# Expert sums of one block and the sample rows as diagonal products on TensorE

**Profile.** One profiled execution on the slowest core, in us unless ns is written; L12 is line 12 of the kernel. 1 busy time (PEld: TensorE's weight loads), 2 busy tenths in 40 slices (PEclk: granted clock), 3 DMA queues, 4 the chain that ended last, 5 costly groups with the idle time before them and its releaser, 6 DMA issues. The chain is left out here.

```text
span 1356.8 us, 15805 instructions
## 1 busy us (share of the span) xinstructions
PE 1163.1 (86%) x6118; PEld 675.3 (50%) x6118; DVE 528.9 (39%) x965; ACT 270.2 (20%) x500; POOL 160.0 (12%) x213
## 2 busy tenths in 40 slices
PE   5999997977998888489999887799999589988880
PEld 5776763543343333278888754355545333433330
DVE  2699994124332221410110244267711343322216
ACT  3121225220000000310110133166622200000003
POOL 1400010001221110200000100022200011211102
PEclk9999998987998898689999988789999889998995
DMA  7413106237999999532524169550054569999985
GB/s 207 99 32 121 65 0 246 107 148 309 418 419 420 421 421 385 211 125 93 186 63 156 69 223 324 197 179 0 0 223 185 216 246 418 418 421 421 420 341 207
DMA packets 97792, 310.88 MB, mean 229 GB/s; under 512 B 22034, under 2 KB 52498, under 8 KB 73128
## 3 DMA queue, kind: packets, MB, share of 16 engines
q1 hardware_dynamic: 87206, 287.41, 55.0%
q0 software_dynamic: 9216, 17.85, 3.5%
q10 hardware_dynamic: 1298, 4.62, 0.9%
HBM read 295.56 MB, written 29.02 MB: 239 GB/s over the span
## 5 line engine op out<-in xcount | busy, mean ns | idle before, releaser
L1769 PE MATMUL psum<-arena 128*64 128x512 f32 x1024 | 248.6, 642 | 45.5 <-DMA arena<-moe_w_up 40.5
L1769 PEld LDWEIGHTS psum<-arena 128*64 128x64 f32 x1024 | 82.0, 147 | 186.9 <-issue 180.7
L511 PE MATMUL psum<-arena 128*128 128x272 f32 x512 | 119.5, 397 | 3.3 <-PEq L146 3.3
L1341 PE MATMUL psum<-arena 128*128 128x272 f32 x512 | 121.0, 398 | 1.6 <-DVE arena L1551 1.0
L1783 PE MATMUL psum<-arena 128*64 128x512 f32 x512 | 116.9, 598 | 1.4 <-DVE arena L2159 1.4
L1603 DVE SCALAR_TENSOR_TENSOR arena<-arena,vec 128x512 f32<-128x512 f32 x169 | 113.3, 743 | 0.0
L2153 DVE TENSOR_TENSOR arena<-arena,psum 128x256 f32<-128x256 f32 x32 | 13.5, 421 | 255.2 <-ACT arena L2015 255.2
L511 PEld LDWEIGHTS psum<-arena 128*128 128x128 f32 x512 | 98.2, 192 | 24.0 <-issue 3.5
L1341 PEld LDWEIGHTS psum<-arena 128*128 128x128 f32 x512 | 97.8, 192 | 23.5 <-issue 2.9
L2015 ACT ACTIVATE arena<-psum 128x256 f32<-128x256 f32 x32 | 12.3, 384 | 324.2 <-PE psum L1769 324.2
L1804 POOL DMA_INDIRECT rows_out<-arena x32 | 50.2, 1568 | 152.0 <-DVE arena L2138 148.3
(11 more groups left out here) (271 smaller groups left out, 1360.3 us busy)
## 6 DMA issues: line engine op xcount, KB each, us to landing
arena<-moe_w_gate SPq DMA_DIRECT2D x64, 1024.0 KB, 22.0
arena<-moe_w_up SPq DMA_DIRECT2D x64, 1024.0 KB, 24.7
arena<-moe_w_down SPq DMA_DIRECT2D x64, 1024.0 KB, 28.5
arena<-cache_k SPq DMA_DIRECT2D x32, 512.0 KB, 5.0
arena<-cache_v SPq DMA_DIRECT2D x32, 512.0 KB, 5.0
arena<-sb_w_qkv SPq DMA_DIRECT2D x12, 1024.0 KB, 6.1
arena<-conv_w_pw SPq DMA_DIRECT2D x16, 512.0 KB, 5.5
arena<-rows_out SPq DMA_DIRECT2D x8, 1024.0 KB, 8.4
```

Of the source, the lines that this page charges most:

```text
L511: last = mm(K.ps[bank + n][:, 0:HALF], w[:, k, h * P:(h + 1) * P], HT[:, k, n * HALF:(n + 1) * HALF], start=(k == 0), stop=(k == KT - 1))
L1341: last = mm(K.ps[2 * h + n][:, 0:HALF], K.c_w[ct % 3][:, k, h, :], HT[:, k, n * HALF:(n + 1) * HALF], start=(k == 0), stop=(k == KT - 1))
L1769: last = mm(out[half[q], :].rearrange("t (m f) -> t m f", m=2), xe[:, k, half[q]], w[:, :, k, :], start=(k == 0), stop=(k == KT - 1))
```

**Timings so far.**

| what | value |
|---|---|
| time, median of 3 runs | 1358.97 us (1358.54 to 1360.64) |
| profiled execution | 1358.72 us, its span 1356.8 us |
| busy share of the span | PE 86%, DVE 39%, ACT 20%, POOL 12% |
| L1127 PE MATMUL 128x512 f32, operands of 128x128 | 128 in 56.4 us |
| L1135 PE MATMUL 128x256 f32, operands of 128x32 at four column groups | 64 in 3.7 us |
| L2009 and L2015 ACT copies from PSUM, 128x512 and 128x256 | 598 and 384 ns |
| layer 0: first product of the next stage | at 586.48 us |
| layer 1: start of the last DVE row scaling (L2237), and its length | 1352.47 us, 1.28 us |

**Reference program.**

```python
for i in range(DEPTH):
    hp = rmsnorm(yp, norm_mix[i])
    hs = rmsnorm(ys, norm_mix[i])
    ...                                   # mixer
    yp = yp + mp
    ys = ys + ms
    yp = yp + hier_moe(rmsnorm(yp, norm_ffn[i]), *mw)   # two experts of 32 for each row
    ys = ys + hier_moe(rmsnorm(ys, norm_ffn[i]), *mw)
yp = rmsnorm(yp, norm_final)
ys = rmsnorm(ys, norm_final)
```

**Patch.** In `stage_ffn`, in both layers, the sums of block 0 and of the sample rows are made by TensorE: ScalarE makes four diagonals beforehand (the weights of the two experts on the diagonal, for block 0 and for the sample rows), TensorE adds up diagonal times first result, diagonal times second result and identity times `X` in PSUM, and ScalarE copies the sums back into `X`: four copies of 32x256 for the sample rows, two of 128x512 for block 0. VectorE keeps the sums of blocks 1, 2 and 3. GpSimd's operations go; the sample rows' scaling in layer 1 is now one VectorE operation. The order of the blocks behind the sums was 0, 1, sample, 2, 3 and is now sample, 1, 0, 2, 3.

```diff
-    mix = V_MIX + 1
+    mixers = [K.region(A_IN + 4 * FG + P * j, P) for j in range(2)]
+    mixers_s = [K.region(A_IN + 4 * FG + 2 * P + NS * j, NS) for j in range(2)]
+    mix, GW, TURN = V_MIX + 1, P // 4, (LAST, 1, 0, 2, 3)
...
-                for b in (0, 1, LAST, 2, 3):
-                    if b == LAST:
-                        sp.wait_ge(t["row_s"], 1)
-                        sp.dma_start(d["y_sample"].rearrange("s t c -> (s t) c"), Y[b][0:NS, 0, :]).then_inc(t["stored"], 16)
-                    else:
-                        sp.wait_ge(t["row"], b + 1)
-                        sp.dma_start(d["y_prompt"][0, b * P:(b + 1) * P, :], Y[b][:, 0, :]).then_inc(t["stored"], 16)
+                for i, b in enumerate(TURN):
+                    sp.wait_ge(t["row"], i + 1)
+                    dst = d["y_sample"].rearrange("s t c -> (s t) c") if b == LAST else d["y_prompt"][0, b * P:(b + 1) * P, :]
+                    sp.dma_start(dst, Y[b][0:ROWS[b], 0, :]).then_inc(t["stored"], 16)
...
+            pe.wait_ge(s["ya"], PAIRS)
+            pe.wait_ge(s["yv"], PAIRS)
+            pe.wait_ge(t["mixers"], 1)
+            pe.wait_ge(s_back[LAST], 16)
+            terms = ((mixers_s[0], Y[LAST][0:NS, 0, :]), (mixers_s[1], Y[LAST][0:NS, 1, :]), (K.ident[:, 0:NS], K.X[0:NS, LAST, :]))
+            for i, (w, x) in enumerate(terms):
+                for j in range(4):
+                    last = mm(K.ps[6][GW * j:GW * (j + 1), 0:2 * P], w[0:NS], x[:, 2 * P * j:2 * P * (j + 1)], start=(i == 0), stop=(i == 2))
+            last.then_inc(t["mixed_s"], 1)
+            pe.wait_ge(s_back[0], 16)
+            for n in range(2):
+                cols = slice(512 * n, 512 * (n + 1))
+                mm(K.ps[4 + n][:], mixers[0], Y[0][:, 0, cols], start=True, stop=False)
+                mm(K.ps[4 + n][:], mixers[1], Y[0][:, 1, cols], start=False, stop=False)
+                mm(K.ps[4 + n][:], K.ident[:], K.X[:, 0, cols], start=False, stop=True).then_inc(t["mixed"], 1)
             if layer == 0:
-                for i, b in enumerate((0, 1, LAST, 2, 3)):
+                for i, b in enumerate(TURN):
                     r = ROWS[b]
                     pe.wait_ge(t["diag"], i + 1)
...
-            x = K.X[0:NS, LAST, :]
-            for j in range(2):
-                pool.wait_ge(t["weighted_s"], j + 1)
-                nc.gpsimd.tensor_tensor(x, Y[LAST][0:NS, j, :], x, ALU.add).then_inc(t["added_s"], 1)
-                pool.wait_ge(t["added_s"], j + 1)
-            if layer == 1:
-                pool.wait_ge(t["scaled_s"], 1)
-                pool.wait_ge(t["gain"], 16)
-                nc.gpsimd.tensor_tensor(Y[LAST][0:NS, 0, :], Y[LAST][0:NS, 1, :], final_gain[0:NS], ALU.mult).then_inc(t["row_s"], 1)
...
+            for j in range(2):
+                a.activation(mixers_s[j][0:NS], K.ident[0:NS, 0:NS], ACT.Copy, scale=K.wts[0:NS, LAST, j:j + 1])
+                last = a.activation(mixers[j], K.ident[:], ACT.Copy, scale=K.wts[:, 0, j:j + 1])
+            last.then_inc(t["mixers"], 1)
+
+            def copied_s():
+                act.wait_ge(t["mixed_s"], 1)
+                for j in range(4):
+                    last = a.activation(K.X[0:NS, LAST, 2 * P * j:2 * P * (j + 1)], K.ps[6][GW * j:GW * (j + 1), 0:2 * P], ACT.Copy)
+                last.then_inc(t["copied_s"], 1)
+
+            def copied():
+                for n in range(2):
+                    act.wait_ge(t["mixed"], n + 1)
+                    a.activation(K.X[:, 0, 512 * n:512 * (n + 1)], K.ps[4 + n][:], ACT.Copy).then_inc(t["copied"], 1)
+
+            def squared(i):
+                b = TURN[i]
+                r = ROWS[b]
+                if b == LAST:
+                    act.wait_ge(t["copied_s"], 1)
+                elif b == 0:
+                    act.wait_ge(t["copied"], 2)
+                else:
+                    act.wait_ge(t["added"], 2 * b)
+                a.activation(squares[b][0:r], K.X[0:r, b, :], ACT.Square, accum_out=K.ss[0:r, b:b + 1]).then_inc(t["square"], 1)
+                act.wait_ge(t["square"], i + 1)
+                a.activation(K.rstd[0:r, b:b + 1], K.ss[0:r, b:b + 1], ACT.Sqrt, bias=K.eps[0:r], scale=1.0 / D).then_inc(t["root"], 1)
...
-            act.wait_ge(s_back[LAST], 16)
-            for j in range(2):
-                a.activation(Y[LAST][0:NS, j, :], Y[LAST][0:NS, j, :], ACT.Copy, scale=K.wts[0:NS, LAST, j:j + 1]).then_inc(t["weighted_s"], 1)
+            copied_s()
             squared(0)
             squared(1)
-            squared_s()
+            copied()
             squared(2)
-            if layer == 1:
-                act.wait_ge(t["rs_s"], 1)
-                a.activation(Y[LAST][0:NS, 1, :], K.X[0:NS, LAST, :], ACT.Copy, scale=K.rstd[0:NS, LAST:NB]).then_inc(t["scaled_s"], 1)
+            squared(3)
+            squared(4)
             if layer == 0:
                 half_out(0)
-            squared(3)
-            if layer == 0:
                 half_out(1)
...
-                    dve.wait_ge(t["added"], 2 * b + j + 1)
-
-            def root(b):
-                dve.wait_ge(t["root"], b + 1)
-                v.reciprocal(K.rstd[:, b:b + 1], K.rstd[:, b:b + 1]).then_inc(t["rs"], 1)
...
+                    dve.wait_ge(t["added"], 2 * b + j - 1)
+
+            def root(i):
+                b = TURN[i]
+                dve.wait_ge(t["root"], i + 1)
+                v.reciprocal(K.rstd[0:ROWS[b], b:b + 1], K.rstd[0:ROWS[b], b:b + 1]).then_inc(t["rs"], 1)
+                dve.wait_ge(t["rs"], i + 1)
...
+            def row_out(i):
+                b = TURN[i]
+                r = ROWS[b]
+                if i == 0:
-                v.scalar_tensor_tensor(out=Y[b][:, 0, :], in0=K.X[:, b, :], scalar=K.rstd[:, b:b + 1], in1=final_gain, op0=ALU.mult, op1=ALU.mult).then_inc(t["row"], 1)
+                v.scalar_tensor_tensor(out=Y[b][0:r, 0, :], in0=K.X[0:r, b, :], scalar=K.rstd[0:r, b:b + 1], in1=final_gain[0:r], op0=ALU.mult, op1=ALU.mult).then_inc(t["row"], 1)
+
+            added(1)
             if layer == 0:
-                added(0)
-                added(1)
                 root(0)
-                diagonal(0, 0)
+                diagonal(0)
                 added(2)
                 root(1)
-                diagonal(1, 1)
-                root_s()
-                diagonal(2, LAST)
+                diagonal(1)
                 added(3)
-                dve.wait_ge(t["turned"], 3)
+                dve.wait_ge(t["turned"], 1)
                 v.tensor_tensor(HT[:, :, SEQ:TOK], small_t, K.vec[:, :, mix:mix + 1].to_broadcast([P, KT, NS]), ALU.mult).then_inc(t["out_s"], 1)
                 root(2)
-                diagonal(3, 2)
+                diagonal(2)
+                root(3)
+                diagonal(3)
                 half_out(0)
-                root(3)
-                diagonal(4, 3)
+                root(4)
+                diagonal(4)
                 half_out(1)
             else:
-                added(0)
-                added(1)
+                added(2)
                 root(0)
                 row_out(0)
-                added(2)
-                root(1)
-                row_out(1)
-                root_s()
                 added(3)
-                root(2)
-                row_out(2)
-                root(3)
-                row_out(3)
+                for i in range(1, NB):
+                    root(i)
+                    row_out(i)
```

More of the change, by code:

```diff
@@ L1697, in stage_ffn @@
         "oh", "idx", "ix", "xt", "xe", "gu", "silu", "h", "ht", "hT", "y", "ya", "yv")}
-    t = {n: K.sem(L + "tail_" + n) for n in ("gain", "added", "added_s", "square", "square_s", "root", "root_s", "rs", "rs_s", "diag", "turned", "out_s", "row", "row_s", "weighted_s", "scaled_s", "stored")}
+    t = {n: K.sem(L + "tail_" + n) for n in ("gain", "mixers", "mixed_s", "mixed", "copied_s", "copied", "added", "square", "root", "rs", "diag", "turned", "out_s", "row", "stored")}
     o = {n: K.sem(L + "over_" + n) for n in ("oh", "idx", "ix", "gather", "xt", "xe", "gu", "silu", "h", "ht", "hT", "y", "ya", "yv", "store", "sent", "w", "chain")}
@@ L2045, in half_out @@
             def half_out(i):
-                act.wait_ge(t["turned"], 5 if i else 2)
+                act.wait_ge(t["turned"], 5 if i else 3)
                 for k in range(KT // 2):
                     a.activation(HT[:, k, 2 * P * i:2 * P * (i + 1)], halves[i][:, k, :], ACT.Copy, scale=K.vec[:, k, mix:mix + 1])
-            act.wait_ge(s_back[LAST], 16)
-            for j in range(2):
-                a.activation(Y[LAST][0:NS, j, :], Y[LAST][0:NS, j, :], ACT.Copy, scale=K.wts[0:NS, LAST, j:j + 1]).then_inc(t["weighted_s"], 1)
+            copied_s()
@@ L2223, in diagonal @@
-            def diagonal(i, b):
+                    dve.wait_ge(t["added"], 2 * b + j - 1)
[4 more added lines that the diff above has]
+                dve.wait_ge(t["rs"], i + 1)
+            def diagonal(i):
+                b = TURN[i]
+                r = ROWS[b]
                 if i >= 2:
```

(9 more changed lines are left out.)

**After the run.** Run time went down by 0.64%.

| | before | after |
|---|---|---|
| time, median of 7 runs | 1359.94 us (1357.73 to 1365.65) | 1351.06 us (1347.32 to 1353.59) |
| ratio | | 0.9936, 95% interval 0.9917 to 0.9955 |
| profiled execution, its span | 1358.72 us, 1356.8 us | 1348.17 us, 1346.2 us |
| layer 0's end: start of the last pair's copy on VectorE to the last copy out on ScalarE | 549.28 to 584.76, 35.48 us | 547.92 to 577.74, 29.82 us |
| layer 1's end: start of that copy to the end of the span | 1321.83 to 1356.8, 34.97 us | 1315.22 to 1346.2, 30.98 us |

The change made the kernel faster by 0.64%, 8.7 us by the ratio. The two profiled executions differ by 10.6 us: 1.36 us arose before layer 0's end began, 5.66 us in that end, -0.41 us between the ends (586.48 to 1321.83 before, 579.46 to 1315.22 after), and 3.99 us in layer 1's end. So 9.65 us come from where the change acts.

The account below looks back on a forecast made before the run. VectorE's sums were taken to bound both layers' ends. Gains of 3.7 us in layer 1 and 3.2 in layer 0 sum to 6.9, taken as 6.6, giving 1352.4 us, range 1349.8 to 1356.2.

Parts of the forecast that it names:

- GpSimd costs VectorE about 5 us in layer 1: Layer 1's end: GpSimd beside VectorE's sums makes four take 8.08 us and a later pair 4.69, costing about 5 us.
- The load back sets VectorE's start, and its work then ends layer 1: Layer 1's end: VectorE starts near 1334.8 with block 1, works 15 us, ends its last scaling near 1350.0 instead of 1353.75.
- The gain in layer 1: Layer 1's end: VectorE's last scaling ends earlier, a gain of about 3.7 us.
- The row scaling that the change adds: Layer 1's end: one row scaling added to VectorE's work, at 1.28 us.
- Taking block 0's two sums (2.6 us) off VectorE: Layer 1's end: the change takes block 0's two sums, 2.6 us, from VectorE.
- The price of block 0's products: Layer 1's end: six TensorE products, 0.44 us each at full clock, take 5.3 us at half and stay beside VectorE's path.
- Layer 0's gain: Layer 0's end: three blocks' turning at 2.7 us each follows the sums; copies end near 581.5, a gain of 3.2 us.
- The end of the sums: Layer 0's end: VectorE's sums end at about 570.6, before three blocks' turning from about 571.5.
- The way to the other side: Layer 0's half-clock products delay turning, and the next stage starts slower or meets weight loads differently: about 1362 us; slower 0.05.

**Why the prediction was right, and where it was not.**

The main cause of the gain is that GpSimd no longer works beside VectorE's sums. With GpSimd's operations left out of the kernel before (the sample rows then lack their experts' sums and the final gain) and nothing else changed, the ends of layers 0 and 1, from VectorE's copy of the last pair's results on, shrank by 4.99 and 5.16 us and the whole time by 0.56% (ratio 0.9944, 0.9926 to 0.9962); the change shrank them by 5.66 and 3.99 us and the time by 0.64%. With two sums of GpSimd that nobody needs put beside the changed kernel, the whole time was again that of the kernel before (ratio 1.0001, 0.9975 to 1.0027).

- **GpSimd costs VectorE about 5 us in layer 1: right.** The prediction read that, in the kernel before, four sums took 8.08 us instead of 5.2 and a later pair 4.69 instead of 2.60, and laid the difference on GpSimd. With GpSimd's operations left out of that kernel they take 5.25 and 2.60 us, which is 4.92 us less.
- **The load back sets VectorE's start, and its work then ends layer 1: right.** The forecast was that VectorE starts with block 1 some 13.0 us after the last pair's copy and ends its last scaling 28.2 us after it; measured were 13.00 us (1315.22 to 1328.22) and 27.95 us (1343.17). The gain in layer 1 was 3.99 us, forecast at 3.7. The row scaling that the change adds, priced at 1.28 us, took 1.27; with GpSimd left out of the kernel before, VectorE doesn't have it, and layer 1's end was 1.17 us shorter than the changed kernel's.
- **Taking block 0's two sums (2.6 us) off VectorE was listed among what the change gives: no gain.** With block 0's sums back on VectorE, layer 1's end took 30.92 us against 30.98: they fit into the time in which VectorE waits for block 1. The sum of the prediction began at that landing, so its number didn't suffer.
- **The price of block 0's products was wrong by a factor of two.** The prediction took 0.44 us for a product of 128x512 at full clock, by 128 records in 56.4 us; but one product leaves two records, so it is 0.88 us. In the changed kernel's layer 1 the six end 7.3 us after block 0 has landed (1326.0 to 1333.3), not 5.3 us, and the clock had risen on the way. It cost nothing, as the copies end at 1334.0 and VectorE asks for this block's root at 1338.9. That was partly luck: at half clock throughout, an estimate by the measured price is 10.6 us, and the products would have ended at 1336.6, with the last copy (0.60 us), the square (1.06) and the root (0.29) still to come.
- **Layer 0's gain was sized too small, and this is most of the miss.** The end of the sums was forecast 21.3 us after the last pair's copy and came at 21.4; then the prediction took 2.7 us for turning one block, half of the 5.41 us for two in the kernel before, which ran at a granted clock of 0.69 on average. Measured were 1.96 us a block at 1.00, so that the end shrank by 5.66 us instead of 3.2. The clock was up because TensorE was at work on the sums from 556 us on. With block 0's sums put back on VectorE and its products taken away, the clock was at 0.50 when the turning began and the end 1.20 us longer; with as many spare products, whose results nobody reads, in their place it was at 1.00 and those 1.2 us were back (one trace of each; the whole times don't tell them apart).
- **The way to the other side**, products that hold up the turning at half clock or a next stage that starts at a lower clock, did not come at a price that counts. In the changed kernel the products ended at 565.7 us, 1.9 us after the sample rows' diagonal was made (563.8), but without block 0's products the end was 1.20 us longer. The next stage did start at a granted clock of 0.50 (579.4 to 581.0 us) where the kernel before had 0.96 (586.4 to 588.0); but that one fell to 0.50 right after (588.0 to 590.0), and from there to the start of layer 1's end the changed kernel took 0.41 us more.

What adds up: 3.7 and 3.2 us were forecast, 6.6 taken, and 3.99 and 5.66 measured in the profiled executions, 9.65 in all, against 8.7 us by the ratio (6.1 to 11.3 us by its interval: 1359.94 us times 0.0045 and 0.0083).

What stays open: how much of the change's gain in layer 0 is the clock and how much the sums is not shown. Leaving GpSimd out of the kernel before started the turning 2.75 us sooner, but also shortened it by 2.23 us, with the clock of the last two blocks at 1.00 instead of 0.69; nine spare products in the kernel before, with GpSimd still there, shortened layer 0's end by 1.79 us, and the whole time showed nothing of it. Each kernel was profiled once, so how far the clock in layer 0's end varies from one execution to the next is not known.

**What to carry to other kernels.**

An operation on GpSimd that nobody waits for can still be on the critical path, if it overlaps VectorE operations that read two tensors from SBUF: compare the length of the same instruction with and without it beside, and move the little work to an engine that is idle there. When work moves to an idle TensorE, look at what TensorE does next: the products may cost nothing and raise the clock for it, as one trace of each kernel showed here for 1.2 us. Work that is taken off an engine which then waits for a transfer gives nothing.

**What the runs showed of the hardware.**

VectorE's sum of two SBUF operands with a scalar, 128x1024 f32, takes 1.28 us alone and waits for a whole sum of GpSimd when that has begun. In the kernel before, the chain of waits and GpSimd's timeline put their turns side by side:

```profile
1332.31 2.17 DVE X L2210
...
1334.50 3.26 DVE X L2210
1337.78 1.30 DVE X L2210
```

```profile
1333.46 3.20 POOL L1991 TENSOR_TENSOR X<-arena,X 32x1024 f32<-32x1024 f32 x1
```

GpSimd's first sum runs from 1331.04 to 1333.38, and VectorE's first ends at 1334.48, 1.1 us later; GpSimd's second ends at 1336.66, and VectorE's second at 1337.76, again 1.1 us later; the third, alone, takes 1.30 us. The Trainium skill, on the page "SBUF — State Buffer", section "Who interferes with whom", says that a VectorE instruction with two SBUF inputs contends with a GpSimd instruction that reads SBUF, and calls the pair of ports that the two engines share an exclusive lock; the rows agree. With two sums of GpSimd put beside the changed kernel, a diagonal of 32x32 that VectorE makes from one tensor and a scalar took 1.56 us instead of 0.23 too, and ended as GpSimd's second sum did, at 568.7 us.

An f32 product of 128x512 takes 0.88 us at full clock and leaves two records: the change's six products in layer 1 stand as twelve, and line 1127's 64 products as 128 in 56.4 us. The Trainium skill, on the page "FP8 and Floating Point Precision", section "TensorE Precision Notes", gives four passes for true f32; an estimate by it, 4 times 512 columns at 2.4 GHz, is 0.85 us, and the rows agree.

The granted clock falls when TensorE pauses, and it can fall when TensorE is busy again. In the kernel before it was 1.00 while the last pair's products ran (545.6 to 549.2 us) and 0.50 from 554.0 to 568.0 us, in which TensorE made no product. With nine spare products in that kernel, it stayed at 1.00 through pauses of 1.50, 0.98 and 0.98 us ahead of 566.60, 569.63 and 574.56, and was still 1.00 until 575.5; from 576.0 to 579.0 us it was 0.50, although TensorE was busy throughout from 574.56 on.
